# Mamba-2 and attention encoder layer: scan operands ahead, conv matmuls in parts, first FFN pairs split

### Which function is being tuned?

```python
def layer(x, pe, kv_cache, ssm_ctx, h0, ffn_ctx, prm):
    h = rmsnorm(x, g_mix)
    q, k, v, z, xbc, dt_raw, gates = jnp.split(h @ w_in, split_at, axis=-1)
    ...                                          # q, k normed per head
    ya = band_attention(q, k, v, rel_bias)       # own chunk + 8 chunks before
    xbc_c = silu(causal_dwconv(concat(ssm_ctx, xbc), conv_ssm_w, conv_ssm_b))   # width 4
    xs, bm, cm = jnp.split(xbc_c, ...)
    dt = softplus(dt_raw + dt_bias)
    y, h_fin = ssd(xs, dt, a_log, bm, cm, h0)
    yb = rmsnorm((y + d_skip * xs) * silu(z), g_ssm)
    gate_a, gate_b = jnp.split(sigmoid(gates + b_gate), 2, axis=-1)
    x = x + (gate_a * (ya @ w_proj_a) + gate_b * (yb @ w_proj_b)) @ w_out
    u = rmsnorm(x, g_ffn) @ w_up
    ug, uv = jnp.split(causal_dwconv(concat(ffn_ctx, u), ffn_conv_w, ffn_conv_b), 2, axis=-1)   # width 3
    x = x + (gelu(ug) * uv) @ w_down
    return x + sigmoid(rmsnorm(x, g_ple) @ w_ple_gate) * (pe @ w_ple), ...

# in ssd, per block, state hc:
    decay = exp(seg) where i >= j               # seg from cumsum(dt * a)
    cb = einsum('bign,bjgn->bijg', cc, bc)
    y = einsum('bijg,bijgr,bjgrp->bigrp', cb, decay, dx) + einsum('bign,bgrpn->bigrp', cc, hc) * exp(acs)
    wj = exp(last - acs) * dx
    h_new = hc * exp(last) + einsum('bjgn,bjgrp->bgrpn', bc, wj)
```

### What was edited?

The scan: CB of blocks 0 and 1 is computed before step 0 and of blocks 2 and 3 right after its first half, each in a bank of its own (4 to 7); B's transposes go two blocks at a time to banks 3 and 2. Bank 3 then holds only x's transposes, which are first in a step; ScalarE copies them before its exponential, and the product of x with its decay weights reads them from PSUM instead of from that copy, after it. Attention: the first x chunk of a round comes before its first unit, the others are dealt out one to four matmuls after each unit, and the conv's taps are placed singly; the z projections use banks 6, 4, 5, 7 instead of 6, 7, 6, 7. The prelude (dt's projection, softplus, cumulative sums, their exponentials and the logarithm of dt) moves from attention's first round and the end of q/k to before and among the q/k chunks. The output projection waits for each part of its input singly. The first two FFN pairs are computed for columns 0 to 255 with the transposes of the last two blocks between them, then for columns 256 to 511. The last third of the down projection goes block by block through both halves, and in the PLE step the small projection follows the large one. The next tile's x is fetched earlier by one place in the order of the loads (after `PG0` instead of `PLE0`), and the residual's load waits for one more event of the scan.

```diff
-            self.xat = {8: (1, 4, 7), 4: (0, 2, 3), 5: (0, 2, 4)}[self.nu]
+            nu = self.nu
+            self.xto = [8 + 16 * (k + 1) // nu if k < nu else 24 + 24 * (k + 1 - nu) // nu for k in range(2 * nu)]
+
+            self.xid = {}
+            for c in range(1, 5):
+                self.xid[1 + min(k for k in range(2 * nu) if self.xto[k] >= 8 * (c + 1))] = c
+            self.xid[0] = 0
...
-        bm_tm = [scr_b(4096 + i * 1024, 512) for i in range(2)]
-        cbm = [scr_b(6144 + i * 1024, 512) for i in range(2)]
-        xtm = [scr_b(8192 + i * 1024, 512) for i in range(2)]
-        xwb = [scr_b(10240 + i * 1024, 512) for i in range(2)]
+        bm_all = scr_b(4096, 2048)
+        bm_tm = [bm_all[:, i * 512:(i + 1) * 512] for i in range(4)]
+        cbm = [scr_b(8192 + i * 1024, 512) for i in range(4)]
+        xtm = [xtw[3][:, i * 256:(i + 1) * 256].bitcast(BF16) for i in range(2)]
+        xwb = [xtw[3][:, 512 + i * 256:768 + i * 256].bitcast(BF16) for i in range(2)]
...
+        ZBANK = (6, 4, 5, 7)
...
+            def dt_proj(T):
+                wv = weights(T, DT0)
+                w.wait_ge(*C.room('ps7', 'p_pre', 'dt_mm', T.n))
+                for b in range(T.nb):
+                    ins = mm_tm(e, bank(7)[0:T.bs, b * 32:(b + 1) * 32], wv, hT, b, T.bs, 8, 32)
+                ins.then_inc(*C.inc('p_pre', 'dt_mm', T.n))
+                C.also('w_used', T.w0 + DT0, of=('p_pre', 'dt_mm', T.n))
+
...
+                    if c == 7:
+                        decays(T)
+                    if c == 9:
+                        dt_turned(T)
                     if c >= 10 and T.kv_out:
                         k_tr(T, c - 10)
                 qk_ss(T, 15)
-                wv = weights(T, DT0)
...
+            def x_mm(T, r, i0, i1):
+
+                for i in range(i0, i1):
+                    cc, kc = 6 * r + i // 8, i % 8
+                    ps = bank(6 + cc % 2)[:, 0:T.ncol]
+                    if kc == 0:
+                        w.wait_ge(*C.at('w_in', T.w0 + _x_blk(cc // 3)))
+                        w.wait_ge(*C.room('ps%d' % (6 + cc % 2), 'x_mm', T.n, cc))
+                    ins = e.matmul(ps, lhsT=wblk(T, _x_blk(cc // 3))[:, kc, cc % 3 * 128:cc % 3 * 128 + 128], rhs=hT[:, kc, 0:T.ncol],
+                                   start=(kc == 0), stop=(kc == 7))
+                    if kc == 7:
...
-                w.wait_ge(*C.room('ps%d' % (6 + cc % 2), 'z_mm', T.n, cc))
-                mm_fm(e, bank(6 + cc % 2)[:, 0:T.ncol], wv, cc % 4 * 128, hT, 8, T.ncol).then_inc(*C.inc('z_mm', T.n, cc))
+                w.wait_ge(*C.room('ps%d' % ZBANK[cc % 4], 'z_mm', T.n, cc))
+                mm_fm(e, bank(ZBANK[cc % 4])[:, 0:T.ncol], wv, cc % 4 * 128, hT, 8, T.ncol).then_inc(*C.inc('z_mm', T.n, cc))
...
             def attention(T):
 
+
                 scores(T, 0, 0)
                 scores(T, 0, 1)
                 for r in range(4):
+                    x_mm(T, r, 0, 8)
                     for k in range(2 * T.nu):
                         pv(T, r, k)
                         if k + 2 < 2 * T.nu:
                             scores(T, r, k + 2)
-                        if k % T.nu in T.xat:
-                            x_mm(T, 3 * (2 * r + k // T.nu) + T.xat.index(k % T.nu))
-                        if r == 0 and k == 2:
-                            decays(T)
-                        if r == 0 and k == 5:
-                            dt_turned(T)
+                        x_mm(T, r, T.xto[k - 1] if k else 8, T.xto[k])
                     for i in range(4):
                         if i == 3 and r < 3:
                             scores(T, r + 1, 0)
@@ -528,19 +553,29 @@
 
                 def cb(b):
...
-                    w.wait_ge(*C.room('ps3', 's_cb', T.n, b))
+                    w.wait_ge(*C.room('ps%d' % (4 + b), 's_cb', T.n, b))
                     ins = None
                     for g in range(4):
-                        ins = e.matmul(bank(3)[0:nt, g * 128: g * 128 + nt], lhsT=R1[:, 16 + g, cols(T, b)], rhs=R1[:, 20 + g, cols(T, b)],
+                        ins = e.matmul(bank(4 + b)[0:nt, g * 128: g * 128 + nt], lhsT=R1[:, 16 + g, cols(T, b)], rhs=R1[:, 20 + g, cols(T, b)],
                                        start=True, stop=True)
...
-                    w.wait_ge(*C.room('ps3', 's_trb', T.n, b))
...
+
+                def trb(j):
+
+                    w.wait_ge(*C.room('ps%d' % (3 - j), 's_trb', T.n, j))
...
+                    w.wait_ge(*C.room('ps3', 's_trx', T.n, p))
+                    for j in range(4):
+                        ins = e.transpose(out=bankb(3)[0:nt, j * 128:(j + 1) * 128], in_=R1[:, 4 * g + j, cols(T, b)], identity=identb)
+                    ins.then_inc(*C.inc('s_trx', T.n, p))
...
                 cb(0)
+                if T.nb > 1:
+                    cb(1)
                 stage1(0)
+                for b in range(2, T.nb):
+                    cb(b)
+                for j in range((T.nb + 1) // 2):
+                    trb(j)
                 for p in range(np_):
                     if p + 1 < np_:
                         stage1(p + 1)
                     for cc in range(16 // np_ * p, 16 // np_ * (p + 1)):
                         gate(cc)
                     stage2(p)
-                    if p % 4 == 1 and p // 4 + 1 < T.nb:
-                        cb(p // 4 + 1)
...
             def out_proj(T):
 
-                w.wait_ge(*C.at('m_add', T.n, 7))
                 for b in range(T.nb):
                     for half in range(2):
                         wv = weights(T, OUT0 + half)
                         bk_ = (2 * b + half) % 4
                         w.wait_ge(*C.room('ps%d' % bk_, 'out_mm', T.n, half, b))
-                        mm_tm(e, bank(bk_)[0:T.bs, :], wv, mT, b, T.bs, 8, 512).then_inc(*C.inc('out_mm', T.n, half, b))
+                        for kc in range(8):
+                            w.wait_ge(*C.at('m_add', T.n, kc))
+                            ins = e.matmul(bank(bk_)[0:T.bs, :], lhsT=mT[:, kc, b * 128: b * 128 + T.bs], rhs=wv[:, kc, 0:512],
+                                           start=(kc == 0), stop=(kc == 7))
+                        ins.then_inc(*C.inc('out_mm', T.n, half, b))
                         C.also('w_used', T.w0 + OUT0 + half, of=('out_mm', T.n, half, b))
                     if b >= 2:
                         norm_tr(T, 'ffn', b - 2)
...
-                for b in range(max(0, T.nb - 2), T.nb):
-                    norm_tr(T, 'ffn', b)
+
+            def up(T, cg, c0, c1, start=True):
+
+                for v in range(2):
...
+                    if start:
+                        w.wait_ge(*C.room('ps%d' % bk_, 'u_mm', T.n, cg, v))
+                    for kc in range(8):
+                        ins = e.matmul(bank(bk_)[:, c0:c1], lhsT=wv[:, kc, v * 256 + cg % 2 * 128:v * 256 + cg % 2 * 128 + 128],
+                                       rhs=hT[:, kc, c0:c1], start=(start and kc == 0), stop=(kc == 7), skip_group_check=True)
+                    if c1 == T.ncol:
+                        ins.then_inc(*C.inc('u_mm', T.n, cg, v))
...
+
+                if T.nb == 1:
+                    norm_tr(T, 'ffn', 0)
+                    w.wait_ge(*C.at('norm_h', T.n, 'ffn', 0))
+                else:
+                    w.wait_ge(*C.at('norm_h', T.n, 'ffn', 1))
+                    for cg in range(2):
+                        up(T, cg, 0, 256)
+                        norm_tr(T, 'ffn', 2 + cg)
+                    w.wait_ge(*C.at('norm_h', T.n, 'ffn', 3))
+                    for cg in range(2):
+                        up(T, cg, 256, 512, False)
+                for cg in range(0 if T.nb == 1 else 2, 24):
+                    up(T, cg, 0, T.ncol)
...
                 for half in range(2):
-                    for kg in range(3):
...
+                    for kg in range(2):
                         for b in range(T.nb):
...
+                            part(half, kg, b)
+                for b in range(T.nb):
+                    part(0, 2, b)
+                    if b >= 2:
+                        norm_tr(T, 'ple', b - 2)
+                    part(1, 2, b)
...
+                    if c == 1:
+                        softplus(T)
+                    if c == 8:
+                        w.wait_ge(*C.at('p_pre', 's_cums', T.n))
...
             def attention(T):
@@ -877,48 +954,44 @@
                     a_exp(T, r, 0)
                     a_exp(T, r, 1)
                     for k in range(2 * T.nu):
+                        if k in T.xid:
+                            x_id(T, 6 * r + T.xid[k])
                         if k % T.nu == T.nu - 1:
                             a_den(T, 2 * r + k // T.nu)
                         if k + 2 < 2 * T.nu:
                             a_exp(T, r, k + 2)
-                        if k % T.nu in T.xat:
-                            x_id(T, 3 * (2 * r + k // T.nu) + T.xat.index(k % T.nu))
...
+                    x_id(T, 6 * r + 5)
+                    x_silu(T, 6 * r)
```

(140 more changed lines are left out.)

144 lines of the change are left out of this document (50 added, 94 removed).

### Where does the old version spend its time?

How to read it: one execution, slowest core, us unless ns; L and a number is a source line. 1 busy time by engine, 2 the same in 40 slices (tenths; PEclk the granted TensorE clock), 3 DMA queues, 4 the chain that set the end, 5 groups by cost and what they waited for, 6 DMA issues and landing times.

```text
span 4880.6 us, 72051 instructions; the slowest of 8 cores (4860.3 to 4880.6 us)
## 1 busy us (share of the span) xinstructions
PE 3876.0 (79%) x22191; PEld 1732.4 (35%) x22191; DVE 2669.7 (55%) x5210; ACT 2315.3 (47%) x3858; POOL 829.1 (17%) x887
## 2 busy tenths in 40 slices
PE   4777777789877997789977998789977897779944
PEld 2233332334323443234423443234423343234432
DVE  2575434566546654467456654467345665476533
ACT  3543345534565335544455345644455345654342
POOL 1041200312003110122103110122003121041111
PEclk9989988899998998999988999989999998989956
DMA  7747971134311452123421343123411344123457
GB/s 159 164 95 185 212 192 50 59 104 161 113 63 55 145 170 95 63 78 139 161 79 47 137 147 103 70 78 134 156 65 57 106 155 148 59 70 134 142 193 249
DMA packets 97665, 584.57 MB, mean 120 GB/s; under 512 B 11844, under 2 KB 15888, under 8 KB 43152
## 3 DMA queue, kind: packets, MB, share of 16 engines
q1 hardware_dynamic: 72912, 478.79, 28.5%
q0 software_dynamic: 24384, 101.18, 10.2%
HBM read 555.33 MB, written 79.88 MB: 130 GB/s over the span
## 4 chain that ended last, share of the span: by engine, by line
PE 60%; DVE 13%; issue 10%; ACT 10%; DMA 7%; DVEq 0%; ACTq 0%; POOL 0%; SPq 0%; POOLq 0%
PE PS L345 37%; PE PS L352 12%; DVE SCR L1175 4%; DMA wsl<-wall 3%; ACT R L837 2%; ACT SCR L857 2%; PE PS L454 1%; DVE R L1154 1%; DMA wsl<-wscr 1%; PE PS L435 1%; ACT SCR L916 1%; PE PS L550 1%; PE PS L553 1%; DVE SCR L1238 1%; ACT SCR L756 1%
## 5 line engine op out<-in xcount | busy, mean ns | idle before, releaser
L345 PE MATMUL PS<-hT,wsl 128*128 128x512 bf16 (+1 forms) x8640 | 1897.1, 373 | 193.6 <-DVE xhalo L1183 87.0
L345 PEld LDWEIGHTS PS<-hT,wsl 128*128 128x128 bf16 x8640 | 783.8, 102 | 1150.4 <-issue 393.5
L1327 DVE SCALAR_TENSOR_TENSOR SCR<-PS,cst_sb,SCR 128x511 f32<-128x511 f32 (+3 forms) x864 | 557.8, 689 | 170.0 <-ACT SCR L969 167.4
L1175 DVE SCALAR_TENSOR_TENSOR SCR<-PS,cst_sb,SCR 128x511 f32<-128x511 f32 (+5 forms) x648 | 444.6, 687 | 264.3 <-ACT SCR L857 234.0
L969 ACT ACTIVATE SCR<-PS,cst_sb 128x512 f32<-128x512 f32 (+1 forms) x432 | 314.4, 733 | 351.7 <-PE PS L345 348.1
L1543 POOL TENSOR_TENSOR R<-SCR 128x512 bf16<-128x512 f32 (+1 forms) x216 | 250.4, 1159 | 1032.0 <-ACT SCR L975 1028.6
L756 ACT ACTIVATE SCR<-xt 128x1024 bf16<-128x1024 f32 (+1 forms) x66 | 69.7, 1057 | 701.2 <-DVE xt L1306 360.3
L837 ACT ACTIVATE R<-PS 128x1024 bf16<-128x1024 f32 (+2 forms) x488 | 310.8, 660 | 167.3 <-PE PS L435 161.2
L454 PE MATMUL PS<-R,vb 128*64 128x512 bf16 (+2 forms) x976 | 167.9, 332 | 259.3 <-DVE R L1154 232.7
L352 PE MATMUL PS<-wsl,R 128*128 128x512 bf16 (+1 forms) x1584 | 353.7, 385 | 17.9 <-DMA wsl<-wall 12.1
L1154 DVE TENSOR_TENSOR R<-R,Et 128x512 bf16<-128x512 bf16 (+2 forms) x320 | 125.7, 396 | 380.0 <-ACT R L837 377.5
(11 more groups left out here) (192 smaller groups left out, 5267.8 us busy)
## 6 DMA issues: line engine op xcount, KB each, us to landing
wsl<-wscr SPq DMA_DIRECT2D x336, 1024.0 KB, 5.0
wsl<-wscr SPq DMA_DIRECT2D x64, 768.0 KB, 4.2
wsl<-wall POOLq DMA_DIRECT2D x42, 1024.0 KB, 13.5
wscr<-wsl SPq DMA_DIRECT2D x42, 1024.0 KB, 11.0
R<-xp SPq DMA_DIRECT2D x32, 512.0 KB, 8.0
xt<-xp POOLq DMA_DIRECT2D x32, 512.0 KB, 6.5
yp<-xt POOLq DMA_DIRECT2D x32, 512.0 KB, 8.6
wsl<-wall POOLq DMA_DIRECT2D x8, 768.0 KB, 10.0
```

What stands on the lines that cost most here:

```text
L345: ins = e.matmul(out, lhsT=wv[:, kc, c:c + 128], rhs=srcT[:, kc, c0:c0 + ncol], start=(kc == 0), stop=(kc == nk - 1))
L1175: e.scalar_tensor_tensor(out=acc[:, s:N], in0=ps[:, 0:N - s], scalar=K('cw', cc * 4 + tap), in1=acc[:, s:N], op0=ALU.mult, op1=ALU.add).th ...
L1327: e.scalar_tensor_tensor(out=acc[:, s:N], in0=ps[:, 0:N - s], scalar=K('fw', chn * 3 + tap), in1=acc[:, s:N], op0=ALU.mult, op1=ALU.add).t ...
```

### What were the times without the change?

| | |
|---|---|
| time before, median of 3 runs | 4915.1 us (4891.15 to 5034.45) |
| profiled execution, its own time | 4882.13 us |
| its span, slowest core | 4880.6 us |
| TensorE (PE) busy | 3876.0 us, 79% |
| VectorE (DVE) busy | 2669.7 us, 55% |
| ScalarE (ACT) busy | 2315.3 us, 47% |
| GpSimd (POOL) busy | 829.1 us, 17% |
| chain that ended last | PE 60%, DVE 13%, issue 10%, ACT 10%, DMA 7% |
| granted TensorE clock, mean over the span | 0.910 |
| scan of one prompt tile | 2057.8 to 2164.2 us from the span's start, 16 steps |
| an undisturbed step of this scan on PE | 4.37 us (2084.68 to 2089.05) |
| DVE L1232, x times decay weights (132 times) | 198.7 us busy, mean 1506 ns |

### What was predicted before the run?

The prediction took TensorE to bound the kernel; terms of 190 (scan), 70 (prelude), 100 (other attention waits) and 20 us (joins) sum to 380, less some 60, giving 4595 us, range 4440 to 4750.

### What happened to the run time?

Change in run time: -6.7%.

The changed kernel takes 4583.85 us (median of 4 runs), 0.933 of the kernel before, 95% interval 0.923 to 0.943. One of the four runs, of 4974 us, had four cores at a granted clock of 0.79 instead of 0.94; it and runs like it are left out of every range and ratio here, which for the changed kernel leaves 4559 to 4607 us. The profiled execution took 4560.35 us, with a span of 4558.7 us against 4880.6 us.

The account below looks back on a forecast made before the run.

Parts of the forecast that it names:

- TensorE is the bound and the gain is idle time plus clock: Whole kernel: TensorE busy 3876.0 of 4880.6 us; matmul work unchanged, gain from idle time removed and fewer matmuls at lower clock.
- nearly all of its 1005 idle us lie inside attention and the scan: Whole kernel: nearly all TensorE idle time is waits for VectorE or ScalarE in those two stages.
- The term for the FFN and PLE joins: Joins of the FFN and PLE stages: 2 to 3 us gained a tile, 20 us in all.
- The scan, forecast 24 us a tile, 190 us in all: Scan: CB ahead removes the mask wait of 146.4 us; 106 us becomes about 82 in each of eight tiles.
- VectorE would keep near TensorE's step of 4.37 us: Scan, rival limit: x's product read from PSUM falls from 2.42 toward 0.68 us, so VectorE keeps near that step.
- a part of the stretch might pass to the next operation: Scan, VectorE: part of the product of x's stretch beside GpSimd may pass to L1238, the product of the decays; no size.
- The prelude, forecast 70 us: Attention's first round, 54 us at clock 0.75, comes close to the second's 43 at 0.92: 8 to 10 us a tile.
- The other attention waits, forecast 100 us: Attention: matmuls dealt out and four z banks remove about a third of the other waits, 100 us.
- The discount of 60 us: Whole kernel: some 60 us taken off the 380 us sum for waits that reappear elsewhere.
- The strongest way to the other side: q/k and attention: late softplus and bias-delaying taps cost 510 us against 380 gained, ending at 5045 us; slower given 0.02.

### Why was the prediction right, and where its terms were off?

The main cause of the measured 7% is idle time of TensorE taken out of two places. In the scan it was waiting for the mask of CB, the product of B and C of a block: with CB computed one block at a time between the steps again, and all else as in the changed kernel, the nine scans took 884.5 us instead of 750.5, and the kernel 4687 us instead of 4559 to 4607. In attention, which fell from 1430.6 to 1277.5 us, moving the prelude (softplus, cumulative sums and exponentials for the scan) among the q/k chunks is worth 78 us, measured alone in the kernel before, and the four PSUM banks for the z projections 34, measured by taking them back.

Point by point:

- **That TensorE is the bound and the gain is idle time plus clock**: right. Its idle time fell by 295 us and its busy time by 27.
- **That nearly all of its 1005 idle us lie inside attention and the scan**: not so. Attention held 403 and the scan 225. Another 303 lay between the matmuls of the other stages and 74 before the first and after the last matmul. The term for the FFN and PLE joins, 20 us, was small accordingly.
- **The scan, forecast 24 us a tile, 190 us in all**: the direction and the cause of the stop were right, the size was not. Measured were 16.6 us a tile and 144 us over nine tiles. The step that failed is that VectorE would keep near TensorE's step of 4.37 us. That step was read on TensorE between two stops, where it ran ahead; VectorE's own steps in that scan were 6.50 us apart. The prediction saw that the stretched product of x would come down to its neighbours' time (1506 to 690 ns on average) and that a part of the stretch might pass to the next operation. All of it passed: the product of the decays went from 694 to 1695 ns, VectorE's busy time rose from 2669.7 to 2716.3 us, and its step only came down to 5.89 us, which is now TensorE's too. With GpSimd's product of head mask and decays, which runs beside it, cut to 4 of 128 columns in three blocks of four, the product of the decays took 718 ns, the step fell from 5.89 to 4.37 us and the scans took 634.3 us. So the missing part of the term is GpSimd's hold.
- **What each half of the scan's change is worth**: CB ahead 134 us with the product from PSUM. The product from PSUM is worth 46 us with CB ahead, but 10 us without it (884.5 us against 894.1).
- **The prelude, forecast 70 us**: the mechanism was right, the size was not. The first round of attention in one tile fell from 53.1 to 39.7 us with the prelude alone moved, and its granted clock rose from 0.75 to 0.88; 78 us left attention. But 15 came back in q/k and more in other stages, and the kernel as a whole gained about 42 us (4834 and 4837 us against 4873 to 4882).
- **The other attention waits, forecast 100 us**: 153 less 78 leaves 75, if the parts add up. Of these 34 are the z banks and only 13 the dealing out of the conv matmuls, which removed 102 us of waits for biased scores and gave most of it back, as waits for conv banks (32) and for the finished output (31) and as busy time (22). About 28 us are left for the x chunk ahead of a round's first unit and the single taps; no run isolates them.
- **FFN and PLE joins, forecast 20 us**: too small. Branches, output projection and down projection gained 77 us together (19.3, 27.4 and 30.7), and FFN up gave back 17. PLE and values differ by 4.5 us, which is within what runs differ by there. Part of this only shifts the border: the transposes of the last two blocks now count to the up stage. These parts were not tried one by one, so their causes are not shown; TensorE's wait for the output projection's input is one that shrank, from 23.0 us in eight waits to 7.7 in seven.
- **The discount of 60 us and the sum**: the terms add up to 380 us, less 60 for waits that reappear; the spans show 322. By stages the scan gave 144 instead of 190, attention with the prelude 153 instead of 170, the joins 55 instead of 20, and q/k took back 21 and the two ends of the kernel 9. About half of the discount is covered by what did come back; the rest made up for terms that were off against each other. The time of 4595 us was 11 us from the measured median, and that closeness is in part luck.
- **The strongest way to the other side** (late softplus, taps that delay the bias by 1 us in each unit): q/k grew by 21 us in all, and the waits for biased scores fell from 232.7 to 110.3 us instead of growing. It did not happen. Its price was also too high, as two of the eight tiles have 32 units and not 64: 448 us instead of 510.

### What carries over to other kernels?

When a stage stops because one engine comes late to a small piece of work, compute that piece ahead into free buffers; but ask first what the other engine's own time per step is, for that is the new bound, and read it on that engine: here TensorE showed 4.37 us between its stops while VectorE took 6.50. Before shortening an operation that is held by another engine, look for what stands next in line: the hold can pass on whole, and then it is the holding operation that has to shrink or move (its shrinking was tried here, its moving was not). Splitting a block of matmuls finely fills one kind of wait and stretches the occupation of its buffer; count both.

### What did the runs show of the hardware?

- A product of VectorE with both inputs in SBUF did not run beside GpSimd's. The product of the decays (L1312) takes 2.42 us when it starts with GpSimd's L1576 (head mask times decays, 1.88 us), and 0.69 us in the last steps of a scan, where that is gone. The product of x whose first input is in PSUM (L1305) takes 0.69 us inside GpSimd's L1586 (state times its decay), and 1.48 us there with the input in SBUF. The Trainium skill, GPSIMD Engine Reference, section 1 (Specifications), says that GpSimd shares its SBUF interfaces with VectorE and contends with instructions that have two SBUF inputs; by that rule, the traces agree.
- The hold works both ways. GpSimd's L1586 takes 1.38 us when it starts 0.22 us after VectorE's L1334, which reads two tensors in SBUF and takes 0.69 us, and about 1.03 us otherwise:

```profile
1924.76 1.04 POOL L1586 TENSOR_TENSOR hst<-hst,exo 128x512 f32<-128x512 f32 x1
```

- In four cases taken from single steps, the held operation is longer by nearly what was left of the other when it started: 1.73 us for 1.86 left (L1312), 0.79 for 0.94 (the product of x from SBUF), 0.34 for 0.47 (L1586) and 0.45 for 0.58 (GpSimd's product beside the product of x from SBUF).
- The two engines fell into step by themselves. GpSimd's L1576 begins when its L1586 ends, and that one waits over ScalarE for VectorE's addition to the state, L1328. So it met the same VectorE operation in nearly every step that has it: in the scan of one prompt tile, L1312 took 2.35 to 2.42 us in ten of the twelve.
